# First stage of a two-block transformer kernel: distance-table rows from ScalarE to VectorE, first addends of the late modulation to ScalarE, one buffer margin from 128 to 288 bytes

## The edit

Four things are changed.

1. The one-hot table is loaded by SP ahead of everything else, the bias tables come first on ScalarE's queue under a semaphore of their own (`bias_in`), seven row loads stand ahead of the silu, and the other loads follow it in one run.
2. The ten table pieces are copied out of PSUM by VectorE (tensor_scalar by -1), after half 1 and ahead of half 2, counted by `rows_made` and `rows_kept`; the two lambda operations move behind half 2. ScalarE issues the five stores of the table rows between its scaled rows and its tile copies, and the exponential of the lambdas behind the tile copies.
3. `LateModulation` gives the first product of each of the eight totals to ScalarE (`start_with`, a Copy with the scale silu[0]), and four of the 64 steps stand in the opening of in_a, ahead of unit 2; the other 60 are spread over eleven units. VectorE's second step of a total waits for `started`.
4. `y1_apart` grows from 32 to 72 floats, 128 to 288 bytes per partition.

```diff
@@ column_stage, scalar
                     st.round_hi(act, u, j, r)
+                    if late is not None:
+                        late.start_with(act, u)
+
+            def open_units(act):
+                opening.scalar(act)
+                for u in range(opening.UNITS):
+                    late.start_with(act, u)
...
+ROWS_LOADED_FIRST = 7
@@ first_stage, sync
+            sp.dma_start(b.hot[:], sources["onehot"]).then_inc(hot_in, 16)
             for h in range(HALVES_AHEAD_OF_X):
                 load_half(h)
@@ first_stage, scalar
+            for dst, src in biases:
+                act.dma_start(dst, src).then_inc(bias_in, 16)
             act.dma_start(b.c[:], sources["c"]).then_inc(c_in, 16)
             table_of(act, ACT.Silu)
+            load_rows(rows[:ROWS_LOADED_FIRST])
+            act.wait_ge(c_in, 16)
+            act.activation(silu, b.c[:], ACT.Silu).then_inc(silu_made, 1)
             for dst, src in extra:
                 act.dma_start(dst, src).then_inc(extra_in, 16)
-            act.dma_start(b.hot[:], sources["onehot"]).then_inc(hot_in, 16)
-            act.wait_ge(c_in, 16)
-            act.activation(silu, b.c[:], ACT.Silu).then_inc(silu_made, 1)
-            for g, (first, end, _) in enumerate(groups):
-                load_rows(rows[len(rows) * g // len(groups):len(rows) * (g + 1) // len(groups)])
-                for c in range(2):
-                    n = 2 * g + c
-                    act.wait_ge(turned, n + 1)
-                    act.activation(b.table_rows[0:end - first, g, c * half:(c + 1) * half],
-                                   psum[0:end - first, n % RING, 0:half], ACT.Copy, scale=-1.0).then_inc(kept, 1)
-                act.wait_ge(kept, 2 * g + 2)
-                act.dma_start(scratch[first:end, :], b.table_rows[0:end - first, g]).then_inc(rows_out, 16)
+            load_rows(rows[ROWS_LOADED_FIRST:])
             table_of_roots(act)
...
+            for g, (first, end, _) in enumerate(groups):
+                act.wait_ge(rows_kept, 2 * g + 2)
+                act.dma_start(scratch[first:end, :], b.table_rows[0:end - first, g]).then_inc(rows_out, 16)
+            for i, (dst, _, _) in enumerate(tiles):
+                act.wait_ge(turned, i + 1)
+                act.activation(dst, psum[:, (pieces + i) % RING], ACT.Copy).then_inc(kept, 1)
             act.wait_ge(lam, 2)
             act.activation(b.sums[:], b.sums[:], ACT.Exp).then_inc(lam_exped, 1)
@@ first_stage, vector
+            for g, (first, end, _) in enumerate(groups):
+                for c in range(2):
+                    n = 2 * g + c
+                    dve.wait_ge(rows_made, n + 1)
+                    dve.tensor_scalar(b.table_rows[0:end - first, g, c * half:(c + 1) * half],
+                                      psum[0:end - first, n % RING, 0:half], -1.0, None, ALU.mult).then_inc(rows_kept, 1)
+            add_half(HALVES_AHEAD_OF_X)
             lv = lam_in.rearrange("p (m t d) -> p m t d", m=2, t=2)
@@ LateModulation
+        rest, units = LATE_LOADS * KD - self.OPENING_STEPS, self.units - FirstNorm.UNITS
+        return self.OPENING_STEPS + rest * max(0, u + 1 - FirstNorm.UNITS) // units
...
+    def start_with(self, act, u):
+        for step in range(self.steps_until(u - 1), self.steps_until(u)):
+            t, k = divmod(step, KD)
             if k == 0:
+                n = t * self.PARTS
+                act.wait_ge(self.loaded[n % self.RING], 16 * (n // self.RING + 1))
+                act.activation(self.total[:, t], self.slots[:, n % self.RING, 0], ACT.Copy, scale=self.silu[:, 0:1])\
+                   .then_inc(self.started, 1)
@@ first_block
-            with nc.sbuf_tensor("y1_apart", [P, 32], F32), Pair(nc, "y1", KD) as y_pair:
+            with nc.sbuf_tensor("y1_apart", [P, 72], F32), Pair(nc, "y1", KD) as y_pair:
```

More of the change, by code:

```diff
@@ L555, in round_unit @@
                     st.round_hi(act, u, j, r)
+                    if late is not None:
[4 more added lines that the diff above has]
+                    late.start_with(act, u)
             rounds_ahead(act, st.units, round_unit, finish_unit, st.rounds,
-                         between=opening.scalar if opening is not None else None if roots is None else roots.root)
+                         between=open_units if opening is not None else None if roots is None else roots.root)
         @block.vector
@@ L817, in table_groups, with first_stage @@
     return groups
-def first_stage(nc, old, buffers, rows, packs, extra, col, square, square_in, sources, x_t, silu, mod, gains, bias,
+def first_stage(nc, old, buffers, rows, packs, biases, extra, col, square, square_in, sources, x_t, silu, mod, gains, bias,
                 scratch, columns, store_scale, lam_in, minus_lam, stream):
@@ L894, in _ @@
                 act.activation(b.scaled[:, i], b.x[:, i], ACT.Identity, scale=b.root[:, i:i + 1]).then_inc(scaled, 1)
+            for g, (first, end, _) in enumerate(groups):
[4 more added lines that the diff above has]
+                act.activation(dst, psum[:, (pieces + i) % RING], ACT.Copy).then_inc(kept, 1)
             act.wait_ge(lam, 2)
             act.activation(b.sums[:], b.sums[:], ACT.Exp).then_inc(lam_exped, 1)
-            for i, (dst, _, _) in enumerate(tiles):
-                n = pieces + i
-                act.wait_ge(turned, n + 1)
-                act.activation(dst, psum[:, n % RING], ACT.Copy).then_inc(kept, 1)
             act.wait_ge(params_turned, 1)
@@ L979, in _ @@
             dve.tensor_reduce(b.sums[:], b.prod[:], AX.X, ALU.add).then_inc(lam, 1)
-            for h in range(HALVES_AHEAD_OF_X, MOD_HALVES):
+            for h in range(HALVES_AHEAD_OF_X + 1, MOD_HALVES):
                 add_half(h)
@@ L1069 @@
 class LateModulation:
-    RING, PARTS = 6, 4
+    RING, PARTS, OPENING_STEPS = 6, 4, 4
     ROWS = KD // PARTS
@@ L1085, in place, with added_until @@
         self.units = units
-        self.added = s.sem("mod_added")
+        self.added, self.started = s.sem("mod_added"), s.sem("mod_started")
     def steps_until(self, u):
-        return LATE_LOADS * KD * max(0, u + 1 - FirstNorm.UNITS) // (self.units - FirstNorm.UNITS)
+        if u < 0:
+            return 0
+        rest, units = LATE_LOADS * KD - self.OPENING_STEPS, self.units - FirstNorm.UNITS
+        return self.OPENING_STEPS + rest * max(0, u + 1 - FirstNorm.UNITS) // units
+    def added_until(self, step):
+        return step - -(-step // KD)
     def load(self, sp):
@@ L1094, in load @@
         if n >= self.RING:
-            sp.wait_ge(self.added, (n - self.RING + 1) * self.ROWS)
+            sp.wait_ge(self.added, self.added_until((n - self.RING + 1) * self.ROWS))
         first = (EARLY + t * MOD_LOAD) * P
@@ L1118, in add_after @@
             total, slot = self.total[:, t], self.slots[:, n % self.RING, row]
-            if row == 0:
+            if k == 0:
+                continue
+            if row == 0 or k == 1:
                 dve.wait_ge(self.loaded[n % self.RING], 16 * (n // self.RING + 1))
-            if k == 0:
-                dve.tensor_scalar(total, slot, self.silu[:, 0:1], None, ALU.mult)\
-                   .then_inc(self.added, 1)
-            else:
-                dve.wait_ge(self.added, step)
-                dve.scalar_tensor_tensor(total, slot, self.silu[:, k:k + 1], total, ALU.mult,
-                                         ALU.add).then_inc(self.added, 1)
+            if k == 1:
+                dve.wait_ge(self.started, t + 1)
+            else:
+                dve.wait_ge(self.added, self.added_until(step))
+            dve.scalar_tensor_tensor(total, slot, self.silu[:, k:k + 1], total, ALU.mult, ALU.add).then_inc(self.added, 1)
+    def start_with(self, act, u):
+        for step in range(self.steps_until(u - 1), self.steps_until(u)):
+            t, k = divmod(step, KD)
+            if k == 0:
+                n = t * self.PARTS
+                act.wait_ge(self.loaded[n % self.RING], 16 * (n // self.RING + 1))
+                act.activation(self.total[:, t], self.slots[:, n % self.RING, 0], ACT.Copy, scale=self.silu[:, 0:1])\
+                   .then_inc(self.started, 1)
     def reduce(self, pe, psum, part, parts):
@@ L3975, in build @@
         first = First(nc, lambda buffers, load: first_stage(
-            nc, old, buffers, rows, used, extra, col, square, square_in,
+            nc, old, buffers, rows, used, biases, extra, col, square, square_in,
             {"square": C["square"], "x": A["x"][0], "ada_w": by_partition, "onehot": C["onehot"],
```

20 lines of the change are left out of this document (13 added, 7 removed).

## What the kernel has to compute

```python
mod = jax.nn.silu(c) @ ada_w[l] + ada_b[l]
sh_m, sc_m, g_m, sh_f, sc_f, g_f = jnp.split(mod[:, None, :], 6, axis=-1)
h = rmsnorm(x, norm_g[l, 0]) * (1.0 + sc_m) + sh_m
p = h @ w_in[l]
...
y = jnp.concatenate([y_a, y_b, y_c], axis=-1) @ w_out[l]
```

## Where the time went without the edit

| | us |
|---|---|
| median of three runs | 2311.45 (2309.64 to 2313.61) |
| profiled execution, its own time | 2307.97 |
| its span | 2306.2 |
| TensorE busy | 2205.0 (96%) |
| VectorE busy | 1066.3 (46%) |
| ScalarE busy | 826.8 (36%) |
| GpSimd busy | 393.9 (17%) |
| end of the first stage on VectorE | 52.31 |

### Its profile

The page is one execution under the profiler, slowest core; times in us unless marked ns, Lnnn a source line. Parts: engine busy times, 40 slices in busy tenths (PEclk is TensorE's granted clock), DMA queues, the critical chain, the costliest instruction groups (busy, mean ns, idle before and its releaser), DMA issues. The chain is left out here.

```text
span 2306.2 us, 28487 instructions
## 1 busy us (share of the span) xinstructions
PE 2205.0 (96%) x10918; PEld 1790.7 (78%) x10918; DVE 1066.3 (46%) x1991; ACT 826.8 (36%) x1361; POOL 393.9 (17%) x396
## 2 busy tenths in 40 slices
PE   5999988998999999999999999998899989999999
PEld 3778876875888888788888877866778878888887
DVE  5775545645455522533333334586753335333322
ACT  5332224544434422433332213344662224333322
POOL 0010442310222200122210002042420000222200
PEclk9999999999999999999999999998999999999999
DMA  8851211211333333233333332201213323333332
GB/s 268 302 135 41 111 27 29 63 47 58 97 94 98 96 94 103 72 93 101 94 96 96 98 96 92 65 19 44 74 38 98 94 81 95 98 100 92 96 92 87
DMA packets 354700, 211.87 MB, mean 92 GB/s; under 512 B 23652, under 2 KB 335250, under 8 KB 354541
## 3 DMA queue, kind: packets, MB, share of 16 engines
q1 hardware_dynamic: 353451, 209.34, 30.8%
q10 hardware_dynamic: 1123, 0.82, 0.2%
HBM read 205.98 MB, written 9.24 MB: 93 GB/s over the span
## 5 line engine op out<-in xcount | busy, mean ns | idle before, releaser
L2344 DVE TENSOR_TENSOR dense_w_lo<-dense_later_raw,dense_w_hi 128x1024 fp32r<-128x1024 f32 x152 | 188.0, 1237 | 480.1 <-ACT dense_w_hi L2339 480.1
L237 PE MATMUL dense_psum<-h_hi,dense_w_hi 128*128 128x512 f32 x800 | 315.3, 394 | 4.9 <-DVE dense_w_lo L2344 2.9
L239 PE MATMUL dense_psum<-h_hi,dense_w_lo 128*128 128x512 f32 x800 | 312.0, 390 | 0.0
L238 PE MATMUL dense_psum<-h_lo,dense_w_hi 128*128 128x512 f32 x800 | 311.8, 390 | 0.0
L2339 ACT ACTIVATE dense_w_hi<-dense_later_raw 128x1024 fp32r<-128x1024 f32 x152 | 157.3, 1035 | 363.7 <-PE dense_psum L239 363.7
L2344 DVE TENSOR_TENSOR ffn_w_lo<-branches_raw,ffn_w_hi 128x1024 fp32r<-128x1024 f32 (+1 forms) x76 | 90.9, 1198 | 260.0 <-ACT ffn_w_hi L2339 260.0
L237 PEld LDWEIGHTS dense_psum<-h_hi,dense_w_hi 128*128 128x128 f32 x800 | 150.5, 188 | 40.4 <-DVE dense_w_lo L2344 4.1
L238 PEld LDWEIGHTS dense_psum<-h_lo,dense_w_hi 128*128 128x128 f32 x800 | 150.6, 188 | 32.7 <-issue 1.4
L239 PEld LDWEIGHTS dense_psum<-h_hi,dense_w_lo 128*128 128x128 f32 x800 | 150.5, 188 | 31.3
L2339 ACT ACTIVATE ffn_w_hi<-branches_raw 128x1024 fp32r<-128x1024 f32 (+1 forms) x76 | 78.7, 1037 | 185.1 <-PE ffn_psum L239 184.6
L237 PE MATMUL ffn_psum<-h_hi,ffn_w_hi 128*128 128x512 f32 x352 | 137.5, 390 | 0.0
(11 more groups left out here) (613 smaller groups left out, 4748.4 us busy)
## 6 DMA issues: line engine op xcount, KB each, us to landing
dense_later_raw<-in_ffn_up_dram SPq DMA_DIRECT2D x44, 512.0 KB, 3.7
late_slots<-in_ada_w_dram SPq DMA_DIRECT2D x32, 512.0 KB, 5.9
branches_raw<-in_w_in_dram SPq DMA_DIRECT2D x24, 512.0 KB, 3.7
dense_later_raw<-in_ffn_w_gate_dram SPq DMA_DIRECT2D x22, 512.0 KB, 3.7
dense_later_raw<-in_ffn_w_up_dram SPq DMA_DIRECT2D x22, 512.0 KB, 3.6
branches_raw<-in_ffn_w_gate_dram SPq DMA_DIRECT2D x22, 512.0 KB, 3.8
branches_raw<-in_ffn_w_up_dram SPq DMA_DIRECT2D x22, 512.0 KB, 3.7
first_slots<-in_ada_w_dram SPq DMA_DIRECT2D x8, 1024.0 KB, 14.5
```

Source lines behind the costliest of these rows:

```text
L237: pe.matmul(out, w_hi, r_hi, start=start, stop=False)
L238: pe.matmul(out, w_hi, r_lo, start=False, stop=False)
L239: return pe.matmul(out, w_lo, r_hi, start=False, stop=stop)
L2344: dve.tensor_tensor(self.lo[:, u % PAIRS, 0:kt], self.raw_of(u)[:, 0:kt], self.hi[:, u % PAIRS, 0:kt].bitcast(F32), ALU.subtract).then_inc ...
```

## Timing with the edit

The kernel now needs 0.66% less time.

The changed kernel takes 2296.18 us (median of four runs, 2292.93 to 2298.56) against 2310.88 for the kernel before in the same comparison: a ratio of 0.9934, 95% interval 0.9917 to 0.9951. That is 14.7 us less (11.3 to 19.2 by the interval), where 14.0 were predicted.

The account below looks back on a forecast made before the run. TensorE, busy 96% of the span, bounds the kernel, but waits on ScalarE in the opening and on VectorE and its transfers in in_a. Gains of 8.1 + 4.7 + 1.2 = 14.0 us gave 2297.5 us, range 2294.6 to 2301.5.

Parts of the forecast that it names:

- The sum: Whole kernel: opening 8.1, in_a 4.7 and y1 1.2 make 14.0 us less, forecast 2297.5 us.
- Opening, 8.1: Before in_a: with the table copies off ScalarE, the gains end at 44.2 us, 8.1 earlier; bounds 6.1 and 10.1.
- half 1 lands at 12, the middle: Opening: half 1 may land from 10 to 14 us; 12 taken, so the rows are done at 22.5.
- Clock, "I count nothing": Start of in_a: TensorE's lower clock level after the changed opening counted as nothing; bounds nothing and 2.5 us.
- in_a, 4.7: Stage in_a: eleven units approach TensorE's pace of 5.44 us each, gaining 4.7 us; bounds 0 and 5.5.
- VectorE loses the 8 first products to ScalarE: In in_a: with 3 adds also moved earlier, VectorE's work falls to 52.8 us, 4.80 a unit.
- the prediction's own signs: Right: in_a's stores 5.44 us apart with at most one exception; wrong: ScalarE idle in front of the first products.
- y1, 1.2: Projection reading y1: the larger margin brings its three kinds of product to 389 ns, gaining 1.2 us; bounds 0 and 1.2.
- Rival 1: In_a stays at the pace of its transfers, waits for late slots growing: 2302.2 us, chance 0.17.
- Rival 2: Opening: ScalarE's 23 row loads in one run hold it back and the opening gains nothing: 2305.6 us, chance 0.06.
- Rival 3: Opening: the leading one-hot table delays halves 0 and 1; opening ends only 0.5 us early: 2305.0 us, chance 0.03.
- Rival 4: In_a: ScalarE's first products wait for late slots ahead of store and rounding, 14.4 us; slower, 2313.6 us, chance 0.04.

Follow-up runs that it names:

- e_late: Kernel before with only the late modulation's first addends on ScalarE and four steps in the opening of in_a: 2306.64 us, ratio 0.9979.
- The square: Four kernels, all with the changed opening: four or no opening steps, first addends on VectorE or ScalarE; eleven units of in_a took 59.83 to 66.56 us.
- e_y1: Kernel before with the y1 margin of 288 bytes alone: 2310.78 us, ratio 0.9998.
- e_open: Kernel before with the change's opening alone, late modulation and y1 margin as before: 2303.24 us, ratio 0.9965.
- e_steps0: Changed kernel with no late-modulation steps in the opening in place of four, first addends still on ScalarE: 2301.83 us, ratio 0.9952.
- e_hot: Changed kernel with the one-hot table's load back on ScalarE's queue behind the other small loads: 2304.25 us, ratio 0.9963.

## Review

### Why the prediction was right

- **The sum.** 14.0 us forecast, 14.7 measured by the medians, with parts of 8.4, 3.8 and 1.2 in the traces against 8.1, 4.7 and 1.2. The parts come to 13.4; the interval (11.3 to 19.2) takes in both, so the closeness of 14.0 to 14.7 is in part luck. The upper end of the range, 2301.5, isn't worked out in the prediction: half 1 at 14 and the whole bound of the clock give 2302.0.
- **Opening, 8.1.** The chain was the predicted one: VectorE's adds set the end, ScalarE is ahead by a little, the pieces follow by 1.07 us. The gain at the gains is 9.74, near the upper bound of 10.1, because the step "half 1 lands at 12, the middle" was over 1 us too late: it landed at 10.8, and the pieces ended at 21.5 in place of 22.5. The adds behind them then took 18.3 us in place of 19.1.
- **Clock, "I count nothing".** The first two units took 1.3 us longer at the lower level, inside the bound of 2.5. The two misses in the opening nearly cancel.
- **in_a, 4.7.** The size was near (3.8; 4.7 in e_late), the reason wrong, and that is luck. The step that failed is "VectorE loses the 8 first products to ScalarE", by which the gain came from a lighter VectorE. The square shows that the four opening steps make all of it, and that the loss of the products costs 1.3 to 2.0 us. The term had the earlier reloads in it, in one sentence without a number. Two of the prediction's own signs say the same: in_a's stores don't stand 5.44 us apart, and ScalarE is idle in front of the first products. The eleven units stay below the 63 us from which it called itself wrong as a whole.
- **y1, 1.2.** As worked out, shown alone by e_y1; the total can't show it.
- **Rival 1** (transfers hold the pace) fell, thanks to the opening steps: without them, in e_open and e_steps0, the stage stays at 65 us and more.
- **Rival 2** fell: the last row load was issued by 14.4 us, and x's last part landed at 17.0. **Rival 3** fell by half 0, which was added from 7.91 us on. The estimate of 1.5 us for the table ahead of it agrees with the 1.4 us by which half 0 lands earlier in e_hot. The table's place was still the right thing to fear, from the other side: late, as in e_hot, it costs the whole opening.
- **Rival 4** is there, in six waits of 25.8 us. It was priced at 14.4 us with 2.4 for each wait, and costs 1.7 to 2.0: only one wait (6.74 us) passed the 6.5 from which it was said to decide. That threshold was the better half of its working; e_hot and e_late, with longest waits of 5.8 and 6.3 us, lost 0.3 and 0.8 us, so the true one lies a little lower.

### What to carry to other kernels

When one change moves work to another engine and also starts it earlier, run the square of the two: here the earlier start made the gain and the move ate a third of it. Before an instruction that waits for a transfer is put on an in-order queue, look at what stands right behind it; one place further back cost nothing at all. When a copy moves to an engine in the chain, the data it copies must be there first, whatever stood ahead of it on the queue.

### What I had not expected of the hardware

- The pitch of matmuls with the same shape follows the address of the moving operand: y products started 231 to 238 ns apart with the pair 352 bytes past a multiple of 512 and the weights at 256 (before, e_open), and 227 ns with the pair at 0 (e_y1, the margin alone). Nothing tells which part of the address matters.
- A load of 412.5 KB took 4.5 us to land from the head of SP's queue and 9 us from ScalarE's queue at 9.34 us, behind halves, x and rows: a load that the chain waits for is worth a place, not only an early issue.
- The lower clock level comes back far behind the opening, in most traces near 340, 1565, 1620 and 1880 us, and single stretches of it are there in one trace and missing in the next. Behind in_a it stood for 44 us in all in the trace before, 58 in the one after and 61 in e_late and e_y1; the time behind in_a is shorter before than after by 3.1 us, and than in e_late and e_y1 by 4.9. So terms of 1 us have to be read from their own stage.
